# A two-layer encoder trunk: recurrence steps two slots behind their projections, layer norm by groups, states and squares on GpSimd

### What is the reference?

```python
def conv_pool_mixer(h, ...):
    z = h @ w_in                                  # value | gate | pooled channels
    a = a_val * sigmoid(a_gate)
    a = causal_depthwise_conv(a, width=31) + dw_b
    a = silu(layernorm(a, ln_g, ln_b))            # over the 512 channels
    p = [(trailing_mean(u_g, w) - u_g) @ pool_w_g for w in (2, 4, 8, 16)] * pool_scale
    return concat(a, p) @ w_out

def hgrn2_mixer(h, ...):                          # 8 heads, state 128 x 128
    q, f_raw, i, g = split(h @ w_in, 4)
    f = lb + (1 - lb) * sigmoid(f_raw); k = 1 - f; b = cumsum(log f) in a chunk
    o = (masked, decayed q k^T) @ i + (q * exp(b)) @ S
    S = exp(b_last) * S + (k * exp(b_last - b))^T @ i
    return (head_rmsnorm(o) * gn_g * silu(g)) @ w_out

for layer in (0, 1):
    h = h + mixer[layer](rmsnorm(h)); h = h + (silu(n @ w1) * (n @ w3)) @ w2   # n = rmsnorm(h)
return rmsnorm(h)
```

### What does the change do?

In the recurrence, `rc` and the head norm run in the second slot behind the projections, the norm is split in `gn` and `og`, and the product that turns the state into bf16 moves from VectorE to GpSimd, between weight loads. The first output projections of the layer begin (`outa`) with six of eight rows. In state passes the order of `ra` and `rb` among the projections is new, and the next pass's squares are made on GpSimd. The layer norm is applied by groups of four (`lna`) among convolutions, and the output projection takes the pooled rows first. The first loads are split over two queues, and the lower bound is made with Exp and a reciprocal in place of Tanh. The matrices of the convolution are loaded for the next pass at the end of the one before.

```diff
                     yield "stat", m, 0
                     yield "in", m, 1, 10
+                    yield "lna", m, 0, 0
                     yield "in", m, 1, 11
+                    yield "lna", m, 0, 1
+                    yield "conv", m, 1, 0
+                    yield "lna", m, 0, 2
+                    yield "conv", m, 1, 1
+                    yield "lna", m, 0, 3
                     for g in range(4):
                         yield "pm", m, 0, g
-                    for jb in range(4):
-                        yield "conv", m, 1, jb
+                    yield "conv", m, 1, 2
+                    yield "conv", m, 1, 3
...
             def recurrence(m):
                 for k in range(8):
-                    for t in range(8):
-                        yield "hp", m, k, t
...
-                        if t == 1:
-                            yield "ln", m, k
-                            if k > 1:
-                                yield "gn", m, k - 2
-                        if t == 2 and k:
-                            yield "ra", m, k - 1
-                        if t == 3:
-                            yield "ex", m, k
-                        if t == 5 and k:
-                            yield "rb", m, k - 1
-                        if t == 7 and k:
-                            yield "rc", m, k - 1
+                    yield "hp", m, k, 0
...
+                    yield "hp", m, k, 1
+                    yield "ln", m, k
+                    if k > 1:
+                        yield "rc", m, k - 2
+                    if k:
+                        yield "ra", m, k - 1
+                    yield "hp", m, k, 2
+                    yield "hp", m, k, 3
+                    yield "ex", m, k
+                    if k:
+                        yield "rb", m, k - 1
+                    if k > 1:
+                        yield "gn", m, k - 2
+                    yield "hp", m, k, 4
+                    yield "hp", m, k, 5
+                    if k > 1:
+                        yield "og", m, k - 2
+                    yield "hp", m, k, 6
+                    yield "hp", m, k, 7
+                yield "outa", m, 0
+                yield "rc", m, 6
+                yield "ra", m, 7
+                yield "outa", m, 1
                 yield "gn", m, 6
-                yield "ra", m, 7
                 yield "rb", m, 7
-                yield "rc", m, 7
+                yield "outa", m, 2
+                yield "og", m, 6
...
             def states(m):
-                squares = [("nsq", m + 1, s, c) for s in range(2) for c in range(8)]
...
                 for p in range(1, 4):
                     x, last = 2 * p, p == 3
-                    for k, t in ((x, 0), (x, 1), (x + 1, 0), (x + 1, 1)):
-                        yield "hp", m, k, t
-                        yield from squares[:2]
-                        del squares[:2]
+                    yield "hp", m, x, 0
+                    yield "hp", m, x, 1
+                    yield "ra", m, x - 2
+                    yield "hp", m, x + 1, 0
+                    yield "hp", m, x + 1, 1
+                    yield "rb", m, x - 2
+                    yield "ra", m, x - 1
+                    yield "hp", m, x, 2
+                    yield "rb", m, x - 1
                     yield "ln", m, x
                     yield "ln", m, x + 1
                     if last:
                         yield "nrm", m + 1, "mix", 0, 0
                         yield "nrm", m + 1, "mix", 0, 1
-                    yield "ra", m, x - 2
-                    yield "hp", m, x, 2
-                    yield "ra", m, x - 1
                     yield "hp", m, x, 3
+                    yield "ex", m, x
                     if last:
                         yield "hn", m + 1, "mix", 0, 0
-                    yield "ex", m, x
-                    yield "rb", m, x - 2
                     yield "hp", m, x + 1, 2
                     yield "hp", m, x + 1, 3
                     yield "ex", m, x + 1
-                    yield "rb", m, x - 1
...
             def rest(m, l):
                 for mo in range(8):
                     yield "out", m, l, 0, mo
-                    if not l and mo == 0:
-                        yield "stat", m, 1
-                    if l and mo == 1:
+                    if l == 0:
+                        if mo == 0:
+                            yield "stat", m, 1
+                        elif mo < 5:
+                            yield "lna", m, 1, mo - 1
+                            yield "pm", m, 1, mo - 1
+                    elif mo == 2:
+                        yield "rc", m, 7
+                    elif mo == 4:
                         yield "gn", m, 7
-                    if not l and mo > 2 and mo < 7:
-                        yield "pm", m, 1, mo - 3
+                    elif mo == 5:
+                        yield "og", m, 7
...
             def pe_program(pe):
...
                     elif kind == "out":
...
-                        b = bank("o", m, "mix", l, s, mo)
-                        ins = k_sum(ps[:, b, 0:n], lambda k: wt[:, k, :], lambda k: src[:, s, k, 0:n], 8, lambda k: mixed(m, l, s, k))
+                        if l and s == 0 and mo < 3:
+                            b, rows = banks.of["o", m, "mix", 1, 0, mo], (6, 7)
+                        else:
+                            b, rows = bank("o", m, "mix", l, s, mo), range(8) if l else (4, 5, 6, 7, 0, 1, 2, 3)
...
             def act_program(act):
-                w.wait_ge(c_dve, "ldiff")
-                act.activation(lb, lb, AF.Tanh, scale=0.5).then_inc(c_act.h, c_act.mark("lb"))
+                act.dma_start(out=par[:, 0:116], in_=par_d[:, 0:116]).then_inc(c_in[0].h, c_in[0].mark("par", by=16))
+                for c in (4, 6):
+                    act.dma_start(out=hT[:, 0, c:c + 2, 0:size(0)], in_=xt[:, c:c + 2, 0:size(0)]).then_inc(x_in[c // 2].h, x_in[c // 2].mark(0, 0, c // 2, by=16))
...
             def pool_program(pool):
+                def state_bf(m, k):
+                    n, ch = size(m), size(m) // 128
+                    w.wait_ge(r_U, m, k, 1, ch - 2)
+                    for hh in range(2):
+                        w.wait_ge(r_ds, m, k, hh)
+                        ins = pool.tensor_tensor(kTt[:, k % 3, hh, 0:n].rearrange("p (c l) -> p c l", l=128), Uv[:, k % 2, hh, 0:ch, :],
+                                                 xr[:, k % 4, hh, 0:ch].unsqueeze(2).to_broadcast([128, ch, 128]), ALU.mult)
+                    ins.then_inc(r_Sb.h, r_Sb.mark(m, k))
...
+                    heads(m, 0, range(8 if full else 4))
+                    if full:
+                        for p in range(4):
+                            if p:
+                                state_bf(m, 2 * p - 1)
+                            for half in range(2):
+                                if p < 3:
+                                    heads(m, p + 1, range(4 * half, 4 * half + 4))
+                                else:
+                                    for mo in range(4 * half, 4 * half + 4):
+                                        w_out(m, 1, mo)
+                                if half == 0:
+                                    state_bf(m, 2 * p)
+                        state_bf(m, 7)
                         w_ffn(m, 1)
+                    else:
+                        for p in range(1, 4):
+                            heads(m, p, range(4))
+                        n = size(m + 1)
+                        w.wait_ge(o_mm, m, "ffn", 0, 1, 7)
+                        for s in range(2):
+                            for c in range(8):
+                                w.wait_ge(*x_landed(m + 1, s, c))
+                                pool.tensor_tensor(sqn[:, s, c, 0:n], hT[:, s, c, 0:n], hT[:, s, c, 0:n], ALU.mult).then_inc(n_sqp.h, n_sqp.mark(m + 1, "mix", 0, s, c))
...
             def sp_program(sp):
-                x_load(0, 0)
-                sp.dma_start(out=par, in_=par_d).then_inc(c_in[0].h, c_in[0].mark("par", by=16))
+                for c in (0, 2):
+                    sp.dma_start(out=hT[:, 0, c:c + 2, 0:size(0)], in_=xt[:, c:c + 2, 0:size(0)]).then_inc(x_in[c // 2].h, x_in[c // 2].mark(0, 0, c // 2, by=16))
+                sp.dma_start(out=par[:, 116:692], in_=par_d[:, 116:692]).then_inc(c_in[2].h, c_in[2].mark("tab", by=16))
...
                     if m and is_full(m - 1):
                         y_store(m - 1, 1)
                         x_load(m, 1)
-                        w.wait_ge(y_out[0], m - 1)
-                        w.wait_ge(y_out[1], m - 1)
-                        w.wait_ge(cm_out, 3)
-                        matrices(m)
...
                         y_store(m, 0)
                         if m + 1 < NP:
                             x_load(m + 1, 0)
+                            w.wait_ge(y_out[0], m)
+                            w.wait_ge(cm_out, 3)
+                            w.wait_ge(o_mm, m, "ffn", 1, 1, 7)
+                            matrices(m + 1)
```

(77 more changed lines are left out.)

44 lines of the change are left out of this document (24 added, 20 removed).

### What does the profiler show before the change?

How to read it: one execution, slowest core, us unless ns; L and a number is a source line. 1 busy time by engine, 2 the same in 40 slices (tenths; PEclk the granted TensorE clock), 3 DMA queues, 4 the chain that set the end, 5 groups by cost and what they waited for, 6 DMA issues and landing times.

```text
span 2469.4 us, 43439 instructions; the slowest of 8 cores (2386.2 to 2469.4 us)
## 1 busy us (share of the span) xinstructions
PE 2116.2 (86%) x15336; PEld 1332.5 (54%) x15336; DVE 969.2 (39%) x1923; ACT 874.2 (35%) x1649; POOL 445.7 (18%) x852
## 2 busy tenths in 40 slices
PE   4889999797999979799978799977899858976797
PEld 1534444553444456456556466554465546865686
DVE  4552215664221456422256421456522323246522
ACT  3341114735111274511274411365312223146421
POOL 1521100033110103221113221111121132211120
PEclk9999999999999999899989899999899978999898
DMA  5535626333554453466563375433466756854594
GB/s 123 136 62 84 105 44 172 77 62 64 75 76 74 98 140 66 65 99 103 107 160 66 60 111 102 79 61 54 91 109 99 162 133 111 149 97 70 82 167 103
DMA packets 152009, 240.43 MB, mean 97 GB/s; under 512 B 56816, under 2 KB 69232, under 8 KB 149232
## 3 DMA queue, kind: packets, MB, share of 16 engines
q0 software_dynamic: 85392, 181.05, 45.6%
q1 hardware_dynamic: 66400, 56.51, 7.5%
HBM read 400.16 MB, written 9.96 MB: 166 GB/s over the span
## 4 chain that ended last, share of the span: by engine, by line
PE 59%; DVE 14%; issue 9%; ACT 7%; DMA 5%; POOL 3%; SPq 3%; DVEq 0%; ACTq 0%; POOLq 0%
PE ps L483 55%; DVE hn L891 5%; DMA w<-ffn_w 3%; DVE Eb L981 2%; PE ps L507 2%; SPq L1200 2%; ACT cvb L725 1%; PE ps L534 1%; DVE kt L1005 1%; DVE St L1034 1%; POOL ta L1097 1%; ACT Lb L783 1%; ACT sqn L669 1%; ACT Fb L764 1%; POOL ta L1105 1%
## 5 line engine op out<-in xcount | busy, mean ns | idle before, releaser
L483 PE MATMUL ps<-hn,w 128*128 128x384 bf16 (+2 forms) x7040 | 1203.5, 330 | 69.1 <-DVE hn L891 29.6
L483 PEld LDWEIGHTS ps<-hn,w 128*128 128x128 bf16 x7040 | 690.0, 99 | 554.3 <-issue 116.5
L483 PE MATMUL ps<-h,w 128*128 128x384 bf16 (+2 forms) x2464 | 410.4, 329 | 20.6 <-DMA w<-ffn_w 19.6
L964 DVE TENSOR_TENSOR h<-ps,tmp 128x384 bf16<-128x384 f32 (+2 forms) x308 | 171.0, 557 | 618.0 <-PE ps L483 590.5
L1071 POOL DMA_DIRECT2D w<-ffn_w x364 | 192.1, 529 | 1123.2 <-PE ps L483 1105.5
L743 ACT ACTIVATE tmp<-ps 128x384 f32<-128x384 f32 (+2 forms) x308 | 150.3, 491 | 623.6 <-PE ps L483 620.8
L483 PEld LDWEIGHTS ps<-h,w 128*128 128x128 bf16 x2464 | 242.3, 99 | 185.9 <-issue 27.1
L669 ACT ACTIVATE sq<-hT 128x384 bf16<-128x384 f32 (+2 forms) x240 | 121.7, 527 | 514.9 <-DVE hT L956 469.2
L956 DVE TENSOR_TENSOR hT<-hT,ps 128x384 f32<-128x384 f32 (+2 forms) x224 | 118.9, 552 | 384.1 <-PE ps L483 384.0
L891 DVE SCALAR_TENSOR_TENSOR hn<-hT,par_sb,rstd 128x384 bf16<-128x384 f32 (+2 forms) x256 | 174.8, 789 | 58.6 <-ACT rstd L664 58.6
L483 PE MATMUL ps<-cat,w 128*128 128x512 bf16 (+2 forms) x640 | 136.9, 368 | 57.7 <-DMA cat<-cvb 27.9
(11 more groups left out here) (126 smaller groups left out, 1494.7 us busy)
## 6 DMA issues: line engine op xcount, KB each, us to landing
w<-ffn_w POOLq DMA_DIRECT2D x308, 256.0 KB, 4.8
w<-ffn_w POOLq DMA_DIRECT2D x56, 704.0 KB, 8.7
w<-hg_in POOLq DMA_DIRECT2D x112, 256.0 KB, 7.5
cmat<-conv_matrices SPq DMA_DIRECT2D x16, 1152.0 KB, 17.2
w<-w_in POOLq DMA_DIRECT2D x60, 256.0 KB, 4.9
w<-w_out POOLq DMA_DIRECT2D x40, 256.0 KB, 4.7
hT<-xt SPq DMA_DIRECT2D x16, 512.0 KB, 10.2
hT<-xt SPq DMA_DIRECT2D x16, 384.0 KB, 5.7
```

The lines of the kernel that those rows point to most:

```text
L483: ins = pe.matmul(out, lhs(k), rhs(k), start=k == 0, stop=k == nk - 1)
L964: dve.tensor_tensor(h1[:, s, j, 0:n], ps[:, banks.of["up", m, l, s, j, 1], 0:n], tmp[:, tr.of["up", m, l, s, j], 0:n], ALU.mult).then_inc( ...
```

### How fast was the old version?

| | |
|---|---|
| time, median of 3 (range) | 2475.16 us (2472.63 to 2652.84) |
| profiled execution: own time, span of the slowest core | 2471.0 us, 2469.4 us (core 1) |
| spans: even cores, odd cores | 2386.2 to 2393.1 us, 2458.6 to 2469.4 us |
| TensorE, matmul busy | 2116.2 us, 86% |
| VectorE, ScalarE, GpSimd busy | 969.2, 874.2, 445.7 us |
| granted TensorE clock, core 1 | 0.952 |

### What was expected?

The prediction took TensorE's idle time on the odd cores, in the mixers, as the bound. Savings of 45, 30, 24, 20 and 10 us summed to 129, discounted by a quarter to about 95: 2380 us, range 2325 to 2430.

### What happened to the run time?

The edit saved 1.2% of the run time.

The changed kernel takes 2445.11 us (2443.16 to 2446.57), a ratio of 0.9881 with a 95% interval of 0.9863 to 0.9899: 1.2% faster, about 30 us. That is slower than the whole forecast range of 2325 to 2430. Some runs of the kernel before and of the experiments were disturbed by a lower clock on one die; all numbers here are from undisturbed ones.

What follows compares the result with a forecast made beforehand.

Steps and rivals of the forecast that it cites:

- The odd cores bound the time, and only TensorE's idle time can be won.: Whole span: odd cores, with five passes, are slowest; TensorE is busy 86%, its winnable idle time outside the feed-forward.
- State passes: Passes that only carry state, idle 20 us each: projections between transposes, copies and products save 10 us each, 30 together.
- undiscounted sum (129): Whole kernel: all forecast savings together, 129 us, before a quarter was taken off for the next limits, leaving about 95.
- The way to the other side: squares late on GpSimd.: State passes: sixteen squares and state products run late on GpSimd, delaying norm and weights; 2485 us; no separate chance given.
- Recurrences: 45 us less.: Recurrences of the two full passes: later state-product reader, split head norm, product off VectorE; 25 us plus 20 us.
- VectorE relieved of the product: Full-pass recurrences: the state product is taken from VectorE; part of the 45 us, with no size of its own.
- masked scores: First full pass's recurrence: named among the small steps read too soon that end TensorE's waits, at 19.9 us.
- near 75% of the shortened stage: Recurrence: VectorE and ScalarE load near 75%, a next limit given as one reason to discount the sum by a quarter.
- Handover: 20 us less.: Between the two full passes: convolution matrices no longer queue ahead of the value copies, saving 20 us.
- Mixers: 6 us less in each of four.: Convolution stages, idle 15 us: normalising by groups and output projection starting with the pooled half hide 6 each, 24 together.
- Start: 10 us less.: Kernel start: a parameter transfer of 13.57 us, split and put first on another queue, saves 10 us.

### Why the prediction missed: the step that paid nothing, and those that paid less

The forecast was 2380 us (2325 to 2430); measured were 2445.11, a gain of 30 us where 95 was forecast. Step by step, as means over the four odd cores:

- *The odd cores bound the time, and only TensorE's idle time can be won.* Right as to the cores: the even ones gained 97 us, which counts for nothing. Incomplete as to time: over an odd core idle time fell by 46 us and busy time rose by 18, so the span fell by 27. The granted clock fell from a mean of 0.953 to 0.941.

- *State passes: transposes, copies and products "now have projections between them", 10 us less in each of three.* This is the step that failed. Their stages took 17.8 us more, part of it because the new order moves 176 matmuls from the mixer behind each into them; over stages and mixers together, where the matmuls are the same, it was 7.8 us more where 48 less were forecast. That is 56 of the 102 us between the undiscounted sum (129) and the outcome (27). The main cause is the state passes' code: with it put back wholly as before, and all else changed, stages and mixers took 588.7 us instead of 601.6 and the kernel 2427 to 2429 instead of 2445. Even then the state stages took 269.5 us against 265.9 before; these 3.6 us stay open. Two things in the code were tested.

  The sixteen squares of a pass, moved to GpSimd, cost 9.8 us in the new order, all of it idle time of TensorE: moved back to ScalarE, which has room, they bring the kernel to 2432.33 us. While GpSimd squares, VectorE's steps between the gate and the keys stretch (two scans 3.98 instead of 2.34 us) or stand until the batch is over (12.82 us for a step of 0.16).

  The new order gains nothing by itself. With fourteen of the sixteen squares left out, stages and mixers took 588.7 us, as much as in the old order with the squares on ScalarE. I had counted "projections between" as hiding. But the transposes were moved ahead of most of them, so they now wait for the keys, while the wait for the copy behind them fell: with the squares on ScalarE in both, TensorE's idle time fell by 3.9 us over three passes instead of 30. And these 3.9 us were lost too, since the same matmuls were then busy for 7.0 us more, at a granted clock of 0.887 instead of 0.911. Why the clock was lower was not tried.

  The two parts reinforce each other: in the old order VectorE was stopped in every pass, a stop of 16 us reached TensorE as 11, and the squares cost 3.4 us; in the new order TensorE waits at just the place that the stop delays, and one stop makes the third stage 8 us longer (89 instead of 81). The stop does not come every time: in a kernel with the same state passes, but the state product of the full passes back on VectorE, no odd core had it, and the squares cost 5.8 us instead of 9.8.

- *The way to the other side: squares late on GpSimd.* The engine and the passes were right, the mechanism not, so that this rival named the right place was in part luck. I expected the squares to hold up the norm and the weight loads; they held VectorE.

- *Recurrences: 45 us less.* The mechanism was right, the size not: 25.2. Idle time fell by 35.0 us, but busy time rose by 10, most of it in the last recurrence, where TensorE's granted clock went from 0.94 to 0.88. The term "VectorE relieved of the product" was worth little: with the product back on VectorE the stages grew by 2.8 us together. The rest came from the new order, of which the later reader, the split norm and the early output projections were not run apart; TensorE's waits for the product fell from 35.1 us to none on core 3, those for the norm from 18.1 to 3.3. Those for the masked scores, which I had named too, did not move (20.3 and 21.4), and those for the copied transposes rose from 5.2 to 14.5. VectorE and ScalarE, which I put near 75% of the shortened stage, have 70 and 66% by my own numbers (102.22 and 95.96 of 145 us).

- *Handover: 20 us less.* It was 7.6. The wait for the gated values fell as forecast, from 21.1 to 7.8 us on core 3, but the first output projection then waited longer for its rows, 19.0 instead of 11.9 us, and 5.7 us for a weight. The clock stayed at 0.79 there.

- *Mixers: 6 us less in each of four.* The three behind state passes gave 10.0 together, but part of that is matmuls that the new order moved out of them; with the state passes as before they gave 8.7, where 18 were forecast. The first lost 6.7. The output projection, which now starts with the pooled rows, waits for ScalarE's scaling of them: 32.0 us over the span of core 3, where it had been 3.9. What another start would give was not tried.

- *Start: 10 us less.* It was 9.6, but the first mixer lost two thirds of it. Making the convolution's matrices early again returned 3.8 us of that.

TensorE's clock follows the gaps in these traces: it is 1.00 in nearly all feed-forward stages, where the engine hardly stops, and 0.77 to 0.96 in mixers and recurrences; every stretch of the record is at full or at half the clock, 2.4 or 1.2 GHz. The Trainium skill, "TensorE: Matmul & The Clock Gate", section "What's actually happening", says that the throttled state is the default and that activity releases it; the trace agrees in that direction, as the stages with few gaps are those at 1.00. That a closed gap also raises the clock is not borne out: in the last recurrence the idle share fell from 32 to 22% and the clock from 0.94 to 0.88, and the new order of the state passes did the same. Why it fell was not tried.

### What carries over to other kernels?

An engine with idle time is not free for work if another engine's critical chain shares its way to memory: look at what runs beside the moved work, step by step, before moving it, and compare with an engine that has slack and no such tie. Moving a reader behind more work helps only if it stands behind all of its chain; ask of each moved step what it now waits for, not what it waited for. And when idle time closes on TensorE, do not count all of it as won: here the idle time fell by 46 us and the same number of matmuls was busy for 18 us more. When a change moves work across the boundary of a stage, count the matmuls on both sides before comparing lengths.

### What did the runs show of the hardware?

One VectorE instruction with two inputs in SBUF can stand for a whole batch of GpSimd instructions: 12.82 us beside sixteen squares of 128x384 that took 12.57, and 15.96 us beside sixteen of 128x512 that took 15.98. GpSimd then ran at full pace (about 0.79 us a square, the 12.57 us over sixteen); where the two took turns, both were slower (19.09 us for fourteen squares of 128x512, against 15.98 for sixteen). The Trainium skill, "SBUF — State Buffer", section "Who interferes with whom", says of the port pair that the two engines share that "it's an exclusive lock", that whoever issues first has it for the whole instruction (this of VectorE's two-port modes), and that a VectorE instruction with two SBUF inputs contends with a GpSimd one that reads SBUF. The trace agrees on who is hit. On how long it goes further: the stop lasted not one GpSimd instruction but sixteen in a row, with no VectorE turn between them. Which of the two patterns a pass gets was the same on most cores but not on all: in the third pass of the changed kernel three odd cores were stopped and one was not, and in the kernel that differed from it only by the state product, which it left on VectorE, none was. What picks the pattern is open.

Against that, the state product, also two SBUF inputs on GpSimd, did little harm in the recurrence: two instructions a slot, of 0.82 us each in the first full pass, between weight loads. What ran beside it on VectorE says why. In that recurrence on core 3 these were 26 steps that take one input from PSUM, which were not slower for it (`qt` took 0.62 us in the eight times beside a product and in the eight without; `tmp` 0.55 in both), and a single one with both inputs in SBUF, `og`, which took 1.09 us instead of 0.90. The other three odd cores show the same. So a look at the operands of the steps beside it would have told this move from that of the squares.
